# Latent heads that begin among the last latent projection chunk's products

## What was changed

The fourth chunk of `UKV` is now computed output tile by output tile: tiles 0 and 1 (banks 0 and 1) whole, then the first score of the heads, then tiles 2 and 3, both in bank 7, between the scores of units 0, 1, 3, 4 and 5. ScalarE empties the four banks one by one, the last two inside the first pair. The rotary split of head 1 is done before the heads start, and GpSimd turns and sums the rotary parts of heads 2 and 3 before the second pair's loads. GpSimd waits for the last chunk's store only before head 6.

```diff
@@ pe_att, body @@
                 for x in xs:
+                    if first and x == 1:
+                        pe.wait_ge(banks_free, UKV["bank0"] + 14)
+                    if first and x == 6:
+                        pe.wait_ge(banks_free, UKV["bank0"] + 16)
                     if not tail:
                         pe_scores(pe, t, b, x)
                         pe_vt(pe, t, b, x)
+                    if first and x in UKV_FILL:
+                        pe_ukv_last(pe, *UKV_FILL[x])
@@ act_att, body @@
+                    if first and x in (2, 6):
+                        act_ukv_last(act, 2 if x == 2 else 3)
@@ pool_mla @@
+            gate(0, (t.b0, 2, -1), (t.b0, 2, -2 * t.b0))
             pool_rotary_load(pool, 2)
-            gate(0, (t.b0, 2, -1), (t.b0, 2, -2 * t.b0))
+            pool_rotary_turn(pool, 2)
+            pool_sum(pool, qrS, 0, 2)
+            pool_sum(pool, qrS, 1, 3)
...
+                if h == 6:
+                    pool.wait_ge(stored, 16 * OUT1A["stored0"])
                 mla_qkv(pool, h, 0, t.ld[0])
-                pool_rotary_turn(pool, h)
-                pool_sum(pool, qrS, 0, h)
+                if h > 2:
+                    pool_rotary_turn(pool, h)
+                    pool_sum(pool, qrS, 0, h)
...
-                pool_sum(pool, qrS, 1, h + 1)
+                if h > 2:
+                    pool_sum(pool, qrS, 1, h + 1)
@@ new @@
+        UKV_BANK = (0, 1, 7, 7)
+        UKV_FILL = {0: (24, 30), 1: (30, 36), 3: (36, 40), 4: (40, 44), 5: (44, 48)}
+        def pe_ukv_last(pe, m0, m1):
+            first = UKV["bank0"] + 12
+            for m in range(m0, m1):
+                f, s, kk, i = m // 12, m // 6 % 2, m // 3 % 2, m % 3
+                n = UKV["slot0"] + 3 * UKV["spc"] + s
+                wp, ap = ((0, UKV["hi"]), (0, UKV["lo"]), (1, UKV["hi"]))[i]
+                if f == 0 and m % 6 == 0:
+                    pe.wait_ge(w_lo, n + 1)
+                if m % 12 == 0:
+                    pe.wait_ge(banks_free, (first - 3, first - 2, first, first + 3)[f])
+                mm = nc.tensor.matmul(PS[:, UKV_BANK[f], :], wsp[:, n % RAW, wp, kk, f * P:f * P + P], A[:, ap + 2 * s + kk, :],
+                                      start=(m % 12 == 0), stop=(m % 12 == 11))
+                if m % 12 == 11 and f < 3:
+                    mm.then_inc(bank_done, 1)
+                if f == 3 and m % 6 == 5:
+                    mm.then_inc(slot_used, 1)
+        def act_ukv_last(act, f):
+            if f == 0:
+                act.wait_ge(stored, 16 * (UKV["stored0"] + 3))
+            act.wait_ge(*((bank_done, UKV["done0"] + 9 + f + 1) if f < 3 else (slot_used, UKV["slot0"] + 4 * UKV["spc"])))
+            nc.scalar.activation(stage[:, f, :], PS[:, UKV_BANK[f], :], ACT.Copy).then_inc(banks_free, 1)
+            if f == 3:
+                act_store(act, UKV, 3)
@@ rot_at @@
-            return h if 0 <= h < t.heads else None
+            return h if 1 < h < t.heads else None
@@ gpsimd @@
-            pool.wait_ge(stored, 16 * OUT1A["stored0"])
+            pool.wait_ge(stored, 16 * (OUT1A["stored0"] - 1))
             pool_mla(pool, MLA)
@@ scalar @@
             act_rot(act, 0)
-            act_evac(act, UKV, 3)
+            act_ukv_last(act, 0)
+            act_rot(act, 1)
+            act_ukv_last(act, 1)
             act_att(act, MLA)
@@ tensor @@
-            for c in range(4):
+            for c in range(3):
                 pe_chunk(pe, UKV, c, ...)
+            pe_ukv_last(pe, 0, 24)
             pe.wait_ge(glog_ok, 1)
-            pe.wait_ge(banks_free, OUT1A["bank0"])
+            pe.wait_ge(banks_free, UKV["bank0"] + 13)
             pe.wait_ge(cmp2_ok, 3)
             pe_att(pe, MLA)
@@ vector @@
             dve_rot(dve, 0)
+            dve_rot(dve, 1)
             dve_att(dve, MLA)
```

## The program it belongs to

```python
def mla_attention(c_q, c_kv, k_rope, positions, g_cq, g_ckv, w_uq, w_ukv):
    q = (rms_norm(c_q, g_cq) @ w_uq).reshape(B_, L, MLA_HEADS, MLA_NOPE + MLA_ROPE)
    q = jnp.concatenate([q[..., :MLA_NOPE], rope(q[..., MLA_NOPE:], positions)], axis=-1)
    kv = (rms_norm(c_kv, g_ckv) @ w_ukv).reshape(B_, L, MLA_HEADS, MLA_NOPE + MLA_V)
    kr = rope(k_rope[:, :, None, :], positions)
    k = jnp.concatenate([kv[..., :MLA_NOPE], jnp.broadcast_to(kr, (B_, L, MLA_HEADS, MLA_ROPE))], axis=-1)
    v = kv[..., MLA_NOPE:]
    o = causal_block_attention(q, k, v, (MLA_NOPE + MLA_ROPE) ** -0.5)
    return o.reshape(B_, L, MLA_WIDTH)
```

## Where the time went without the edit

| what | value |
|---|---|
| time, median of 3 runs | 2245.36 us (2245.03 to 2245.36) |
| the profiled execution's own time | 2246.86 us |
| its span in the profile | 2245.1 us |
| TensorE busy | 2212.3 us (99%) |
| VectorE busy | 1026.3 us (46%) |
| ScalarE busy | 820.2 us (37%) |
| GpSimd busy | 407.2 us (18%) |
| share of TensorE in the chain that ended last | 95% |

### One profiled run, no edit

One profiled execution on the slowest core, in us unless ns is written; L12 is line 12 of the kernel. 1 busy time (PEld: TensorE's weight loads), 2 busy tenths in 40 slices (PEclk: granted clock), 3 DMA queues, 4 the chain that ended last, 5 costly groups with the idle time before them and its releaser, 6 DMA issues.

```text
span 2245.1 us, 30421 instructions
## 1 busy us (share of the span) xinstructions
PE 2212.3 (99%) x11723; PEld 1826.5 (81%) x11723; DVE 1026.3 (46%) x1911; ACT 820.2 (37%) x1477; POOL 407.2 (18%) x699
## 2 busy tenths in 40 slices
PE   8999999999999999999999999999999999999998
PEld 7888888888888788888888878888887878777887
DVE  5632456556532356643353441442112357666534
ACT  6532323333323434422342223322222455555322
POOL 1726112322221012200010111100000154221100
PEclk9999999999999999999999999999999999999999
DMA  7645444454446346563353447444533675554632
GB/s 286 203 141 138 124 132 116 130 148 128 119 119 197 117 138 221 172 218 99 109 168 106 142 150 231 131 132 145 160 112 99 199 233 184 171 188 139 215 101 94
DMA packets 168205, 345.65 MB, mean 154 GB/s; under 512 B 21792, under 2 KB 32368, under 8 KB 165636
## 3 DMA queue, kind: packets, MB, share of 16 engines
q1 hardware_dynamic: 107408, 188.51, 28.0%
q0 software_dynamic: 31376, 98.44, 13.8%
q10 hardware_dynamic: 29283, 56.84, 6.9%
HBM read 279.89 MB, written 63.83 MB: 153 GB/s over the span
## 4 chain that ended last, share of the span: by engine, by line
PE 95%; issue 1%; DVE 1%; ACT 1%; DMA 1%; POOL 0%; DVEq 0%; ACTq 0%; POOLq 0%
PE PS L244 80%; PE PS L1841 3%; PE PS L1830 2%; PE PS L296 1%; PE PS L2012 1%; PE PS L587 1%; PE PS L2367 1%; PE PS L2541 1%; PE PS L2156 1%; PE PS L2037 1%; PE PS L2543 1%; PE PS L658 1%; PE PS L1227 0%; ACT wsp L206 0%; PE PS L1574 0%
## 5 line engine op out<-in xcount | busy, mean ns | idle before, releaser
L244 PE MATMUL PS<-A,wsp 128*128 128x512 f32 (+2 forms) x5136 | 1142.1, 383 | 2.3 <-ACT stage L349 1.5
L244 PEld LDWEIGHTS PS<-A,wsp 128*128 128x128 f32 (+1 forms) x5136 | 935.1, 188 | 196.0 <-issue 8.1
L213 DVE TENSOR_TENSOR wsp<-wraw,wsp 128x1024 fp32r<-128x1024 f32 (+1 forms) x357 | 431.6, 1210 | 888.6 <-ACT wsp L206 887.5
L244 PE MATMUL PS<-wsp,A 128*128 128x512 f32 x2928 | 747.5, 400 | 3.7 <-DVE stage L1912 1.8
L206 ACT ACTIVATE wsp<-wraw 128x1024 fp32r<-128x1024 f32 (+1 forms) x357 | 371.3, 1043 | 899.7 <-PE PS L244 869.0
L244 PEld LDWEIGHTS PS<-wsp,A 128*128 128x128 f32 x2928 | 531.8, 188 | 106.0 <-issue 9.4
L349 ACT ACTIVATE stage<-PS 128x512 f32<-128x512 f32 (+1 forms) x150 | 85.5, 589 | 104.6 <-PE PS L244 100.0
L1877 ACT ACTIVATE S<-PS 128x256 f32<-128x256 f32 (+3 forms) x160 | 62.8, 393 | 120.4 <-PE PS L1830 119.6
L1885 ACT ACTIVATE S<-PS,stats 128x256 f32<-128x256 f32 (+3 forms) x160 | 74.6, 467 | 75.2 <-DVE stats L1922 64.4
L1841 PEld LDWEIGHTS PS<-S 128*128 128x128 f32 x640 | 93.0, 191 | 10.2 <-issue 1.1
L1841 PE MATMUL PS<-S 128*128 128x128 f32 x640 | 94.4, 274 | 0.6 <-issue 0.6
(11 more groups left out here) (378 smaller groups left out, 1763.4 us busy)
## 6 DMA issues: line engine op xcount, KB each, us to landing
wraw<-in_even_w_in_dram SPq DMA_DIRECT2D x112, 512.0 KB, 3.7
wraw<-in_odd_w_in_dram SPq DMA_DIRECT2D x88, 512.0 KB, 3.6
wraw<-in_w_out_dram SPq DMA_DIRECT2D x80, 512.0 KB, 3.8
wraw<-in_mem_w_kv_dram SPq DMA_DIRECT2D x32, 512.0 KB, 4.3
yO<-stage ACTq DMA_DIRECT2D x12, 1024.0 KB
yE<-stage ACTq DMA_DIRECT2D x10, 1024.0 KB
S<-yO POOLq DMA_DIRECT2D x36, 256.0 KB, 3.6
hA<-stage ACTq DMA_DIRECT2D x8, 1024.0 KB
```

The costliest lines, as they stand in the source:

```text
L213: nc.vector.tensor_tensor(wsp[:, q, 1, :, 0:j["cols"]], wraw[:, q, :, 0:j["cols"]], wsp[:, q, 0, :, 0:j["cols"]].bitcast(F32), ALU.subtrac ...
L244: mm = nc.tensor.matmul(dst, lhs, rhs, start=(s == 0 and kk == 0 and i == 0), stop=(s == j["spc"] - 1 and kk == 1 and i == 2))
```

## Measured

Run time stayed within half a per cent, up by 0.14%.

The changed kernel took 2248.39 us (median of 20 runs, 2246.90 to 2252.43) beside 2245.37 us for the kernel before (20 runs, 2244.30 to 2247.01). The ratio is 1.0014, 95% interval 1.0008 to 1.0020: about 3 us slower, where 1.9 us faster was forecast.

The account below looks back on a forecast made before the run. The prediction took TensorE to bound the kernel, and a ScalarE-VectorE ping-pong the hand-over to the latent heads. Its terms, -3.7 - 0.8 - 1.4 + 4 = -1.9 us, gave 2243.4 us, range 2239.5 to 2247.5.

Parts of the forecast that it names:

- the 4.5 us of earlier start: First pair of heads: its chain of splits, maximum and exponential begins 3.7 us earlier and loses a 0.8 us rotary split.
- An estimated 4 us of idle time: Before the seventh unit, TensorE waits an estimated 4 us for ScalarE to empty bank 7, eating most of the gain.
- The first score comes 3.7 us earlier: At the heads' start, the first score moves from 1817.70 to near 1814.0 us, 3.7 us earlier.
- 24 products fewer: Last latent chunk: moving 24 products behind the first score should bring that score forward by 5.5 + 0.7 us.
- 2.5 us lost to the weight slot: Last latent chunk: TensorE wants the second weight slot near 1807.3, its split ends at 1809.8; about 2.5 us lost.
- This chain begins 3.7 us earlier and loses 0.8 us: First pair: the chain of about 3.6 us a round begins 3.7 us earlier, without the odd head's 0.8 us rotary split.
- The later rotary wait of 1.38 us also goes: After the first pair's start, a later rotary wait of 1.38 us disappears, counted as -1.4 us.
- The named way to slower, a fall of the clock: Two new idle stretches halve TensorE's speed for some 6 us each, giving 2250 us; slower by over 0.2% had chance 0.14.

## Afterwards

### Why the prediction was wrong

The change made the kernel about 3 us slower (2248.39 us beside 2245.37, ratio 1.0014, interval 1.0008 to 1.0020), and the main cause is one wait: TensorE stood still 5.14 us before the first pair's seventh unit (the third query block of its second head), because bank 7, which now held the last projection tile, was copied out by ScalarE only after its fourth weight split and its sixth exponential. With that copy alone moved ahead of the fifth exponential, into idle time of ScalarE, the wait vanished and the kernel took 2244.01 us, 4.4 us less than the changed kernel (4.0 us by their ratios to the kernel before, 0.9996 and 1.0014). The step that failed is the 4.5 us of earlier start that the forecast set against this wait: the first score came only 1.7 us earlier, and TensorE came to the wait at 24.06 us where it had begun the same unit at 24.82, so 0.8 us stood against 5.14. Places below are counted from the last chunk's first product (1805.94 us in the span before, 1806.56 after).

- **"An estimated 4 us of idle time" at bank 7.** The forecast saw that the copy of bank 7 stands behind the fourth split and the sixth exponential. The mechanism was right and the size was short: 5.14 us. TensorE finishes its queue at about 1830.6 us and the copy ends at 1835.7.

- **"The first score comes 3.7 us earlier."** This is one of the two steps that failed most. It summed TensorE's own terms (24 products fewer, 2.5 us lost to the weight slot) and took the inputs for ready. The weight-slot wait did come, at 2.26 us, but it set nothing: the first score came 1.7 us earlier (10.02 us after the mark instead of 11.76), when the first head's keys had landed. When ScalarE split that slot before it emptied the chunk before, the slot wait was gone, TensorE waited 3.88 us for the keys instead, and the kernel took 2248.79 us. The key load was issued at 1809.74 us and took 6.6 us to land; the chunk store of 1024 KB (1807.38) was moving at the same time. The forecast had not looked at when that load lands, though the trace of the kernel before shows it: there the same load was issued at 1809.20 and took 7.1 us, so it landed near 1816.3, and the forecast's first score at 1814.0 could not have had its keys without an earlier load.

- **"This chain begins 3.7 us earlier and loses 0.8 us", 4.5 us in all.** This is the other failed step. The chain is the round of ScalarE's split, VectorE's split, the next maximum and the exponential, which the forecast took for the pace of the first pair. It reached its sixth maximum at 27.89 (1834.45 - 1806.56) instead of 28.72 (1834.66 - 1805.94), 0.8 us sooner. The first score gave only 1.7 us. Six products now stand between the first and the second score, so the second exponential, which the first split follows, gained only 0.9 us (13.94 instead of 14.82, 1820.50 and 1820.76 in the timelines). One rotary split left the chain, but VectorE's first weight split took 2.24 us instead of 1.23 beside GpSimd's turning. In the kernel before it was the fourth split that ran beside GpSimd, at 1.70 us; its sixth maximum follows it:

```profile
1833.03 1.70 DVE L213 TENSOR_TENSOR wsp<-wraw,wsp 128x1024 fp32r<-128x1024 f32 x1 [0.52 <-ACT wsp L206]
1834.66 0.28 DVE L1520 TENSOR_REDUCE stats<-PS 128x1 f32<-128x128 f32 x1
```

- **The terms were summed as if they lay on one path.** They did not. Before, TensorE ran ahead of the chain: it began the seventh unit at 24.82, while the chain reached its sixth maximum only at 28.72. The new wait tied the seventh unit to the end of that chain (29.21). What the chain gained could not pay for TensorE's lost lead, so the seventh unit came 4.4 us later although the chain gained 0.8. The forecast's terms up to there, -3.7 - 0.8 + 4, say 0.5 us sooner.

- **"The later rotary wait of 1.38 us also goes."** Right. This is TensorE's wait, in the kernel before, for the third head's rotary split. The third head's rotary score waits for nothing in the changed kernel, and the stretch from the third to the fourth head fell from 9.14 us to 7.49. That is why 4.7 us of loss at the third head is 3.0 at the fourth. With the rotary part alone, put into the kernel before, the time was 2243.67 us (ratio 0.9991, interval 0.9982 to 1.0000), so that part is not what costs.

- **The named way to slower, a fall of the clock.** The 2250 us that the forecast gave for it lies near the measured time, but for another reason. The clock did fall after the wait, to the lower of its two levels. Three stretches of the changed kernel (the columns are the span, the busy time of TensorE, its weight loads, VectorE, ScalarE and GpSimd with the number of instructions, the granted clock, DMA share, GB/s):

```profile
1816.60:1830.60 14.00, 14.00 (x76) 11.20 (x76) 8.73 (x13) 8.71 (x17) 8.62 (x7) 1.00 0.52 159
1830.60:1835.80 5.20, 0.06 (x2) 0.04 (x1) 3.33 (x8) 3.05 (x7) 0.11 (x1) 0.85 0.86 302
1835.80:1841.00 5.20, 5.20 (x19) 4.50 (x20) 0.91 (x3) 1.94 (x5) 0.00 (x0) 0.50 0.85 299
```

and two of the kernel before:

```profile
1818.00:1826.90 8.90, 6.61 (x35) 4.47 (x33) 4.99 (x10) 6.68 (x12) 4.64 (x9) 0.97 0.65 211
1826.90:1834.50 7.60, 7.60 (x36) 6.99 (x37) 5.96 (x9) 3.78 (x8) 3.50 (x4) 0.58 0.96 305
```

  The changed kernel ran 5.2 us at 0.50, 1.2 GHz, right after 5.2 us of idleness. But the kernel before had its own slump, 7.6 us at 0.58, after 2.3 us of idle time spread over 8.9. So the fall does not explain the difference between the two: from the seventh unit to the third head the changed kernel took 6.67 us, the one before 6.38. With the copy moved early, TensorE kept a granted clock of 1.00 throughout this part and took 5.51 us. The Trainium skill says the same in "TensorE: Matmul & The Clock Gate", Part 1: activity releases the full clock and idleness withdraws it. These stretches agree, with 0.50 after the idle 5.2 us.

What stays open: with the wait removed, the full change (2244.01 us) and its rotary part alone (2243.67 us) cannot be told apart by their times, and only the second's interval ends as low as 1.0000. The profile puts the fourth head 0.6 us sooner in the first of the two, one execution each, but from the mark to the end of the span they take practically the same, 436.8 and 436.9 us. The interleaving by itself has therefore no gain that was shown.

### What to carry to other kernels

When work is spread into a stage's start-up, look for the new buffer that the stage has to give back, and find where the instruction that empties it stands in its engine's order: here a copy of 0.59 us, ready 5 us earlier, stood behind a split and an exponential, and tied an engine that ran ahead to the slowest chain. Before counting an earlier start as gain, check in the trace when its inputs land; a wait that ends before the next one costs nothing, and removing it returns nothing. Split a change into its parts and time each alone: the rotary part, added on the side, took 2243.67 us, no more than the whole change with its wait removed (2244.01 us).

### What the hardware showed that was not expected

A weight split on VectorE took 2.24 us while GpSimd turned rotary parts, and 1.23 us in the rounds without GpSimd. Of the two GpSimd multiplications in that stretch the first took 1.27 us and the second 2.26; where the same two operations ran with VectorE idle, from 1803.97 on, both took 1.29. With the rotary part alone the same split took 2.02 us and the second multiplication 2.24. The Trainium skill, "GPSIMD Engine Reference", 1. Specifications, says that GpSimd shares its interfaces to SBUF (the on-chip memory of the operands) with VectorE and contends with VectorE instructions that have two SBUF inputs. The split has two, and this trace agrees. The rows read as if whichever instruction began later waited for the other to end: in the changed kernel the split began at 1821.94 with 1.16 us of the first multiplication left and took 1.01 us longer, and the second began with 1.11 us of the split left and took 0.97 longer. With the copy moved early it was the split that began first, at 1820.25; it kept its 1.22 us, and the multiplication that began at 1820.81 took 1.81.

Two nearly equal waits for the same weight slot were followed by different clocks: after 2.26 us of idleness 18 products took 6.00 us in the changed kernel, and after 2.21 us they took 4.38 us with the copy moved early. So the length of the wait alone does not tell these two apart. Within the changed kernel's stretch the granted clock was 0.55 from 1810.3 to 1814.1 us, most of it at the lower level, and 1.00 from there on. The granted clocks of the two stretches, the changed kernel's first:

```profile
1806.60:1816.60 10.00, 7.50 (x26) 5.43 (x24) 3.32 (x4) 4.15 (x7) 8.62 (x13) 0.83 0.77 265
```

and with the copy moved early:

```profile
1804.90:1814.90 10.00, 5.86 (x25) 4.23 (x24) 3.26 (x4) 5.80 (x8) 8.60 (x13) 1.00 0.78 259
```

In both the first score came 10.0 us after the chunk began, since the keys landed then. The slower clock ahead of the wait for that load cost nothing here.
